# Splitting a quarter of the second attention's turned weight tiles on GpSimd

### What is the reference?

```python
N_HEADS, HEAD_DIM, Q_BLOCK, S = 8, 64, 128, 1024
def one_block(args):                       # per block of 128 queries
    i, q_blk, c_blk = args
    s = jnp.einsum('bqhd,bkhd->bhqk', q_blk, k).astype(jnp.float32) * scale
    s = s + c_blk[..., None] - cum_k
    ...
    s = jnp.where(mask[None, None], s, -jnp.inf)      # key position <= query position
    p = jax.nn.softmax(s, axis=-1)
    return jnp.einsum('bhqk,bkhd->bqhd', p.astype(v.dtype), v)
...
attn = fox_attention(q, k, v, log_f)
u = jax.nn.silu(layer_norm_2(causal_depthwise_conv(conv_val * sigmoid(conv_gate), conv_w, conv_b), ...))
return jnp.concatenate([attn, u], axis=-1) @ w_o
```

### Which lines change?

Of the tiles of each step, tile 1 of four and tiles 0 and 3 of eight are split in another way. ScalarE copies them plainly from PSUM to a new buffer PTF2 (four of them, in SBUF); GpSimd then writes PT2H from it and subtracts PT2H from it into PT2L. GpSimd does this behind the scaling of the unit that follows the one in which the tile is turned. TensorE issues the products of these tiles four units after the turn, not two. The next turn into the same PSUM bank waits for the plain copy of such a tile instead of the subtraction.

```diff
--- before.py
+++ after.py
@@ -573,6 +573,7 @@
         SPL = [at(f"SPL{j}", [HALF], F32R, XREG + 24576 + 2048 * j) for j in range(4)]
         OT2 = [at(f"OT2{b}", [T], F32, M + 8192 + 4096 * b) for b in range(2)]
         OTT2 = at("OTT2", [HALF], F32, M + 16384)
+        PTF2 = [at(f"PTF2{b}", [HALF], F32, EX + 4096 + 2048 * b) for b in range(4)]
         MKF2, MKR2 = at("MKF2", [P], F32, M + 29696), at("MKR2", [P], F32R, M + 30208)
         FL = [at(f"FL{i}", [T], F32, M + 17408 + 4096 * i) for i in range(3)]
         SUM3 = at("SUM3", [HALF], F32, HREG + 65536)
@@ -758,6 +759,27 @@
         def last_tile(z, which):
 
             return max(TB[which][z, x] for x in range(tile_count(z, which)))
+
+        POOL_TILES = {4: (1,), 8: (0, 3)}
+
+        def pooled(z, j):
+
+            return j in POOL_TILES[tile_count(z, "f")]
+
+        POOLED = [x for x in TILES["f"] if pooled(*x)]
+        PN = {x: n for n, x in enumerate(POOLED)}
+        F_LAG = {x: 4 if pooled(*x) else PV_LAG["f"] for x in TILES["f"]}
+
+        def products_at(u):
+
+            return [x for w in spread_f if w <= u for x in spread_f[w] if w + F_LAG[x] == u]
+
+        spread_f = spread("f")
+        FIRST_F, LAST_F = {}, {}
+        for u in range(max(spread_f) + 5):
+            for x in products_at(u):
+                FIRST_F.setdefault(x[0], x)
+                LAST_F[x[0]] = x
 
         def weights_of(z, i4):
 
@@ -1384,15 +1406,35 @@
                             if left and s + h and h in (3, 0):
                                 ada_tile(*left.pop(0))
                 else:
-                    for s in range(16):
-                        for i4 in range(4):
-                            n = (4 * (s % 2) + i4 + 1) * P
-                            pool.wait_ge(vector_done, upto("rc", "f", 4 * s + i4))
+                    def split_tile(z, j):
+
+                        tb, c0 = TB["f"][z, j], max(0, j - 4 * (z % 2)) * P
+                        w_, src = tb % PT_RING["f"], PTF2[PN[z, j] % 4]
+                        if tb < 4:
+                            pool.wait_ge(v_high_stored[tb], upto("vhs", tb))
+                        elif tb < 8:
+                            pool.wait_ge(v_low_stored[tb - 4], upto("vls", tb - 4))
+                        else:
+                            pool.wait_ge(products_done, upto("pvt", "f", tb - PT_RING["f"]))
+                        pool.wait_ge(scalar_done, upto("ptf", "f", tb))
+                        g.tensor_scalar(PT2H[:, w_, c0:HALF], src[:, c0:HALF], 1.0, 0.0, ALU.mult, ALU.add).then_inc(gpsimd_done, 1)
+                        did(gpsimd_done, ("pth", "f", tb))
+                        pool.wait_ge(gpsimd_done, upto("pth", "f", tb))
+                        g.tensor_tensor(PT2L[:, w_, c0:HALF], src[:, c0:HALF], PT2H[:, w_, c0:HALF].bitcast(F32),
+                                        ALU.subtract).then_inc(gpsimd_done, 1)
+                        did(gpsimd_done, ("ptl", "f", tb))
+
+                    tiles = spread("f")
+                    for u in range(max(tiles) + 2):
+                        s, i4 = u // 4, u % 4
+                        if s < 16:
+                            pool.wait_ge(vector_done, upto("rc", "f", u))
                             x = weights_of(s, i4)[:, :]
                             g.tensor_scalar(x, x, RC[s % 2][:, i4:i4 + 1], 1.0, ALU.mult, ALU.mult).then_inc(gpsimd_done, 1)
                             did(gpsimd_done, ("P", "f", s, i4))
-                            if left and i4 in (0, 3):
-                                ada_tile(*left.pop(0))
+                        for z, j in tiles.get(u - 1, []):
+                            if pooled(z, j):
+                                split_tile(z, j)
             split_until(len(SLOTS))
 
 
@@ -1868,18 +1910,18 @@
                                              stop=True, skip_group_check=True)
                             ins.then_inc(products_done, 1)
                             did(products_done, ("sc", "f", u))
-                        for z, j in tiles.get(u - PV_LAG["f"], []):
+                        for z, j in products_at(u):
 
                             tb, hd, G = TB["f"][z, j], z // 2, z % 2
                             c0 = max(0, j - 4 * G) * P
-                            last = j == 4 * G + 3
-                            if j == 0:
+                            first, last = FIRST_F[z] == (z, j), LAST_F[z] == (z, j)
+                            if first:
                                 pe.wait_ge(v_loaded[hd % 2], upto("vl", hd))
                                 if z >= 2:
                                     pe.wait_ge(vector_done, upto("pvfree", "f", z - 2))
-                            pe.wait_ge(vector_done, upto("ptl", "f", tb))
+                            pe.wait_ge(*of("ptl", "f", tb))
                             mm(PS[:, 6 + z % 2, c0:HALF], VS2[hd % 2][:, j, :], PT2H[:, tb % PT_RING["f"], c0:HALF],
-                               start=j == 0, stop=False, skip_group_check=True)
+                               start=first, stop=False, skip_group_check=True)
                             mm(PS[:, 6 + z % 2, c0:HALF], VS2[hd % 2][:, j, :], PT2L[:, tb % PT_RING["f"], c0:HALF],
                                start=False, stop=last, skip_group_check=True).then_inc(products_done, 1)
                             did(products_done, ("pvt", "f", tb), *([("pv", "f", z)] if last else []))
@@ -1887,7 +1929,7 @@
 
                             tb = TB["f"][z, j]
                             if tb >= 2:
-                                pe.wait_ge(vector_done, upto("ptl", "f", tb - 2))
+                                pe.wait_ge(*of("turned", "f", tb - 2))
                             for q4 in range(max(0, j - 4 * (z % 2)), 4):
                                 pe.wait_ge(gpsimd_done, upto("P", "f", z, q4))
                                 ins = nc.tensor.transpose(PS[:, 4 + tb % 2, q4 * P:(q4 + 1) * P],
@@ -1939,6 +1981,13 @@
             def weights_high2(z, j):
                 tb, c0 = TB["f"][z, j], max(0, j - 4 * (z % 2)) * P
                 act.wait_ge(products_done, upto("tr", "f", tb))
+                if pooled(z, j):
+                    n = PN[z, j]
+                    if n >= 4:
+                        act.wait_ge(gpsimd_done, upto("ptl", "f", TB["f"][POOLED[n - 4]]))
+                    A(PTF2[n % 4][:, c0:HALF], PS[:, 4 + tb % 2, c0:HALF], ACT.Copy).then_inc(scalar_done, 1)
+                    did(scalar_done, ("ptf", "f", tb), ("turned", "f", tb))
+                    return
                 if tb >= PT_RING["f"]:
 
                     act.wait_ge(products_done, upto("pvt", "f", tb - PT_RING["f"]))
@@ -3399,7 +3450,7 @@
                         dve.wait_ge(scalar_done, upto("pth", "f", tb))
                         v.tensor_tensor(PT2L[:, w_, c0:HALF], PS[:, 4 + tb % 2, c0:HALF],
                                         PT2H[:, w_, c0:HALF].bitcast(F32), ALU.subtract).then_inc(vector_done, 1)
-                        did(vector_done, ("ptl", "f", tb))
+                        did(vector_done, ("ptl", "f", tb), ("turned", "f", tb))
 
                     for u in range(4 * 15 + OTA_AT["f"] + 1):
                         s, i4 = u // 4, u % 4
```

### Where does the old version spend its time?

One profiled execution on the slowest core, in us unless ns is written; L12 is line 12 of the kernel. 1 busy time (PEld: TensorE's weight loads), 2 busy tenths in 40 slices (PEclk: granted clock), 3 DMA queues, 4 the chain that ended last, 5 costly groups with the idle time before them and its releaser, 6 DMA issues.

```text
span 2329.2 us, 32528 instructions
## 1 busy us (share of the span) xinstructions
PE 2224.6 (96%) x11183; PEld 1856.4 (80%) x11183; DVE 1585.5 (68%) x2296; ACT 855.4 (37%) x1538; POOL 1529.4 (66%) x1401
## 2 busy tenths in 40 slices
PE   5999999999999999999999988899999999999998
PEld 3788889888888877777877867777788888888887
DVE  3855665668795699986899969877887344444434
ACT  3331112223221688862343447833421222222223
POOL 2655556745994788746789854357788766666652
PEclk8999999999999999999999989999999999999999
DMA  9445445514467556534343486553442211111152
GB/s 361 116 127 172 131 139 166 183 49 156 140 192 231 166 159 177 136 100 177 87 131 108 143 210 156 142 185 104 165 131 91 67 55 55 55 55 54 55 181 91
DMA packets 197729, 314.33 MB, mean 135 GB/s; under 512 B 34044, under 2 KB 86968, under 8 KB 196288
## 3 DMA queue, kind: packets, MB, share of 16 engines
q1 hardware_dynamic: 161520, 221.43, 33.1%
q10 hardware_dynamic: 36048, 90.82, 10.5%
HBM read 251.34 MB, written 60.85 MB: 134 GB/s over the span
## 4 chain that ended last, share of the span: by engine, by line
PE 51%; DVE 9%; issue 3%; POOL 2%; ACT 2%; DMA 1%; SPq 0%; ACTq 0%; DVEq 0%; POOLq 0%
PE PS L1405 14%; PE PS L1407 14%; PE PS L1406 14%; PE PS L1830 2%; DVE PS L3298 1%; POOL ACC L1340 1%; PE PS L1819 1%; DVE PTL L3353 1%; DVE PB L3373 1%; PE PS L1820 1%; DVE TT L3122 1%; PE PS L1893 1%; PE PS L1881 1%; DVE HXL L2729 0%; PE PS L1883 0%
## 5 line engine op out<-in xcount | busy, mean ns | idle before, releaser
L1405 PE MATMUL PS<-HXH,WH 128*128 128x512 f32 x1664 | 658.5, 396 | 25.9 <-DVE HXL L2866 5.5
L1406 PE MATMUL PS<-HXL,WH 128*128 128x512 f32 x1664 | 651.5, 392 | 0.0
L1407 PE MATMUL PS<-HXH,WL 128*128 128x512 f32 x1664 | 651.0, 391 | 0.0
L1236 POOL TENSOR_TENSOR WL<-RAW,WH 128x512 fp32r<-128x512 f32 x400 | 569.4, 1424 | 33.3
L1233 POOL TENSOR_SCALAR WH<-RAW 128x512 fp32r<-128x512 f32 x400 | 315.6, 789 | 413.5 <-PE PS L1407 247.5
L1405 PEld LDWEIGHTS PS<-HXH,WH 128*128 128x128 f32 x1664 | 314.6, 189 | 99.6 <-DVE HXL L2866 5.5
L1407 PEld LDWEIGHTS PS<-HXH,WL 128*128 128x128 f32 x1664 | 314.5, 189 | 66.4
L1406 PEld LDWEIGHTS PS<-HXL,WH 128*128 128x128 f32 x1664 | 314.8, 189 | 66.0 <-issue 1.9
L3166 DVE TENSOR_TENSOR Y<-PS,Y 128x1024 f32<-128x1024 f32 x56 | 68.5, 1224 | 101.4 <-PE PS L1407 101.4
L1382 POOL TENSOR_SCALAR PB<-PB,RC 128x640 f32<-128x640 f32 (+1 forms) x128 | 99.1, 783 | 49.5 <-DVE RC L3383 49.4
L1405 PE MATMUL PS<-AHH,WH 128*128 128x512 f32 x320 | 124.9, 390 | 0.8 <-ACT Y L2393 0.4
(11 more groups left out here) (413 smaller groups left out, 4815.9 us busy)
## 6 DMA issues: line engine op xcount, KB each, us to landing
RAW<-in_ada_w SPq DMA_DIRECT2D x160, 256.0 KB, 2.8
RAW<-in_w_in_ab SPq DMA_DIRECT2D x88, 256.0 KB, 2.7
XX<-XR ACTq DMA_DIRECT2D x4, 4096.0 KB, 14.4
RAW<-in_w_in SPq DMA_DIRECT2D x56, 256.0 KB, 2.7
RAW<-in_w_ffn_in SPq DMA_DIRECT2D x112, 128.0 KB, 2.2
RAW<-in_w_ffn_out SPq DMA_DIRECT2D x54, 256.0 KB, 3.6
XR<-XX ACTq DMA_DIRECT2D x3, 4096.0 KB, 13.4
RAW<-in_w_in_c SPq DMA_DIRECT2D x40, 256.0 KB, 2.7
```

Of the source, the lines that this page charges most:

```text
L1236: g.tensor_tensor(WL[:, sw, 0:m], raw_of(n)[:, 0:m], WH[:, sw, 0:m].bitcast(F32), ALU.subtract).then_inc(gpsimd_done, 1)
L1405: mm(out, wh, xh, start=first, stop=False, **kw)
L1406: mm(out, wh, xl, start=False, stop=False, **kw)
L1407: return mm(out, wl, xh, start=False, stop=last, **kw)
```

### How fast was the old version?

| | before |
|---|---|
| median time | 2332.96 us |
| profiled execution, span | 2329.2 us |
| TensorE, VectorE, ScalarE, GpSimd busy | 96%, 68%, 37%, 66% |
| second attention, first to last turn (L1893) | 1389.0 to 1524.8 us |
| GpSimd subtraction of 128x512, in all x400 (L1236) | 1424 ns each |
| GpSimd rounding copy of 128x512, in all x400 (L1233) | 789 ns each |

### What happened to the run time?

Change in run time: +0.49%.

The kernel with the change takes 2344.94 us (median of four runs, 2340.12 to 2346.96) against 2333.0 us before: ratio 1.0049, 95% interval 1.0033 to 1.0064. It is slower by 12 us.

A forecast was written before the change was run, and what follows sets the result against it. The prediction took VectorE to set the pace in the second attention. New TensorE waits of 27 us less 15 us given back made 12 us slower than 2333.0 us: 2345 us, range 2330 to 2358.

The forecast's parts named there:

- its sum: Second attention: 27 us of new TensorE waits less 15 us given back, net 12 us slower.
- VectorE's pace: Second attention: VectorE sets the pace, busy 19.32 of 20 us; losing 24 of 96 subtractions takes 15.2 us off it.
- Late in the light units: Tile 3 of eight's split makes TensorE stand some 2.5 us, tile 1 of four about 1 us; tile 0 about in time.
- the new waits: TensorE waiting for GpSimd's splits in the second attention: about 3.4 us in each of eight heads, 27 us.
- GpSimd's work on weights: GpSimd's own rows of 128x512, used to size a split: 0.766 + 1.664 = 2.4 us, 2.2 by the page's means.
- what is given back: What TensorE loses to VectorE in the second attention, at most 16 us; nearly all counted as given back, 15 us.
- scalings that tile 3 pushes back: GpSimd's next scalings, delayed after tile 3 of eight, make tile 1 of four wait about another 1 us.
- The prediction's strongest rival: TensorE's heavy units delay late products past GpSimd's finish; half of VectorE's 15.2 us saved, about 2325 us; chance of faster 0.16.

### Why was the prediction right, and where its sum was not?

**The main cause.** TensorE stands still 20.5 us for splits of GpSimd that end after their products are due, and gets back only 14.2 - 2.7 = 11.5 us of waits for VectorE's subtractions. With nothing changed but GpSimd's order, the split ahead of the next unit's scaling and not behind it, the kernel took 2333.05 us, which is the time before (ratio 1.0002, 0.9992 to 1.0012). So it is the place in GpSimd's queue that costs the 12 us, not the 24 splits as such, nor the products' new order, which that run keeps. Nor did the kernel win anything with the better place: TensorE then still waited 11.0 us for GpSimd and 5.0 us for VectorE, against 14.2 us for VectorE before.

**VectorE's pace.** The prediction took VectorE for the engine that sets the pace, with 15.2 us of its work moved away. Its subtractions did go, but being rid of work is not the same as being waited for less: what TensorE lost to it fell by 11.5 us. With tile 0 of eight alone on GpSimd, eight subtractions fewer and no new wait, the time was 2330.38 us (ratio 0.9993, 0.9982 to 1.0003): no gain that can be measured.

**Late in the light units.** The prediction said that the split of tile 3 of eight would end some 2.5 us after its product was due, that tile 1 of four would cost about 1 us more, and that tile 0 would be in time. Measured: tile 3 waits 1.5 to 2.3 us, 13.0 in all; tile 1 waits 0.5 to 1.9 us, 7.5 in all; tile 0 never. Ahead of tile 3's product stand, one behind the other, a minimum of 1024 columns, a reciprocal, a scaling of 1.02 us and a split of 1.9 us, while TensorE has only the rest of the 1024-wide unit, one short unit (scores of 128 columns) and the scores of the next (256 columns) to do. Tile 3 alone on GpSimd took 2345.91 us, tile 0 alone 2330.38 us, with the same number of splits.

**Mis-sized: the new waits.** The prediction's sum had 27 us of them, eight heads of 2.5 us at tile 3 and about 1 us at tile 1, and 20.5 us came. Most of the difference is tile 3, 13.0 us in place of 20. The split was taken as 2.2 to 2.4 us from GpSimd's work on weights, and took 1.90; and one head of the eight had no wait at tile 3.

**Mis-sized: what is given back.** The sum had 15 us, nearly all that TensorE was taken to lose to VectorE (16 us by an estimate from one window; the trace has 14.2). Given back were 11.5. Net, the waits are 9.0 us longer, not 12.

**Missing: the clock.** TensorE's busy time rose by 4.7 us with the same 11183 matmuls. Behind some waits the granted clock falls to its lower level, 1.2 GHz in place of 2.4, for a few us: 0.73 in the mean of 1472 to 1476 us, after a wait of 1.98 us. The Trainium skill ("TensorE: Matmul & The Clock Gate", section "HAM oscillation — how this bites in real kernels") tells of waits between groups of matmuls after which TensorE starts again at the low clock; this trace agrees, but not for each wait. That the clock is what made the matmuls longer was not tried alone. Executions of one kernel fit it: of ten with all products of split tiles one unit later, the one with a mean clock of 0.988 took 2333.24 us and the one with 0.983 took 2343.34 us. The profiled span grew by 13.6 us: 8.9 us more idle time of TensorE, about the 9.0 us of net waits, and these 4.7 us. That the predicted 2345 us met the measured 2344.94 us so closely is luck, two errors that cancel: 3 us too much net waiting, and a clock that was not counted.

**The lateness of tiles does not add up.** The prediction summed tile 3 and tile 1, and put tile 1's wait down to scalings that tile 3 pushes back. With tile 1 of four and tile 0 of eight on GpSimd, and tile 3 not, the kernel took 2337.88 us and waited 15.8 us at tile 1 (in an execution of 2342.36 us), so tile 1 is late by itself; with tile 3 alone it waited 12.5 us; with all three, 20.5. Read from these waits, a wait at the one gives GpSimd time for the other.

**The other way.** The prediction's strongest rival was that TensorE's heavy units would keep it behind GpSimd, and the kernel be faster. That holds for tile 0, due in the long units (scores of 640 to 1024 columns), and not for the tiles that are due in the short ones (128 to 512). With all products of split tiles one unit later the waits for GpSimd fell to 6.4 us and the time to 2338.15 us. Why that run still lost 5.6 us to before stays open: TensorE's busy time rose by 4.6 us, but 2 us of what its profiled execution lost lie ahead of the second attention, where nothing was changed.

### What carries over to other kernels?

An engine with idle time is not an engine with time at the right moment: before moving work to it, follow one item through its queue, from what the instruction ahead of it waits for to the instant of its use, in the shortest units of the loop as well as in the mean. Put the moved work ahead of the queue's next wait where its inputs are there already; here that took the loss away, and still won nothing. And do not add up the saving on the busy engine: count the waits for it that end, and what stalls on TensorE do to its clock.

### What did the runs show of the hardware beyond that?

GpSimd's scaling of 128x1024 took 1.12 to 1.13 us in six of the eight heads after the change and 2.10 us in two. One of the two, at 1451.21, stands where VectorE multiplied two SBUF tensors of 128x1024 into SBUF; that multiplication took 1.83 us, and 1.20 us at its shortest. After, 1446 to 1452 us, timeline:

```profile
...
1450.48 1.83 DVE L3496 TENSOR_TENSOR CA<-CA,CRST 128x1024 f32<-128x1024 f32 x1
1451.21 2.10 POOL L1433 TENSOR_SCALAR PB2O<-PB2O,RC 128x1024 f32<-128x1024 f32 x1
...
```

Read as one waiting for the other: GpSimd's subtraction ends at 1451.23, 1.20 us later would be 1452.43, and VectorE ends at 1452.31; 1.12 us later would be 1453.43, and GpSimd ends at 1453.31. The Trainium skill ("SBUF — State Buffer", section "SBUF: two separate sides") says that a VectorE operation with two SBUF inputs and a GpSimd operation that reads SBUF exclude each other for the whole instruction; these numbers agree. In the two heads with the long scaling tile 1 of four waited 1.48 and 1.50 us, in three of the others 0.53 to 0.54: about 2 us of the 20.5 us of waits for GpSimd may come from there.

The length of a wait alone did not decide whether the clock fell: 1.98 us to 1469.32 was followed by 0.73, but 2.00 us to 1433.52 by 1.00 up to 1444 us.

GpSimd's subtraction of 128x512 took 1.28 us here and 1.42 in the weight splitting (L1258), the copy 0.62 and 0.79 (L1255); what makes the difference was not tried.
